# Cross attention moved inside the mLSTM stage of a hybrid encoder layer, a head's output transposed later, x read back later

## What was changed

Four things move; the arithmetic is the same except that some buffers are shared.

1. The cross attention stage and its border disappear. Its memory part goes into the mLSTM stage. ScalarE normalises mem behind the first four raw pieces, TensorE does the transposes behind projections 5 and 7, and the keys, their sums and the values behind projections 17 to 27. Keys now use one bank (2) and the sums one bank (3), so the keys of head 1, 2 and 3 wait for VectorE's product of the head before, which VectorE does behind its evictions 4, 7 and 10.
2. The query part goes into the last head's slot and is cut in two. First `raw`, `sq`, `stat`, `inv`, `qn` run for all 16 blocks between the four groups of outputs, and the normalised queries are kept. Behind head 3's transposes the second part makes scores, softmax and values for 16 blocks with two sets of banks. The weights of the third and fourth query head are issued by POOL behind its sums of groups 2 and 3.
3. In every slot `norm_y` and `y_out` of the head before move behind the scans and behind the first group of outputs.
4. In the merge the first three blocks of x are read behind units 5, 10 and 15.

```diff
@@ sp_merge
             if tb == 3:
                 sp.wait_ge(*G["cadd"].at("end", b, 0))
+            else:
+                sp.wait_ge(*G["pgm"].at(b, 5 * (tb + 1)))
             sp.dma_start(out=xT[:, tb], in_=xs_d[b, tb]).then_inc(*G["xin%d" % tb].done("m", b, by=16))
@@ pool_mlstm
+        for hd in range(4):
+            if hd >= 2:
+                pool.wait_ge(*G["ckr"].at(b, hd - 2))
+            pool.dma_start(out=c_wk[hd % 2], in_=wck_d[hd]).then_inc(*G["ckw%d" % (hd % 2)].done(b, hd, by=16))
+            if hd == 1:
+                pool.dma_start(out=c_wv, in_=wcv_d).then_inc(*G["cwcv"].done(b, by=16))
         for hd in range(4):
+            if hd == 3:
+                for n in range(2):
+                    pool.dma_start(out=c_w[n], in_=wst_d[8 + n]).then_inc(*G["cw%d" % n].done(b, n, by=16))
...
                 pool.tensor_tensor(out=hg, in0=hg, in1=m_ht[g % 2], op=ALU.add).then_inc(*G["mh"].done(b, hd, g))
+                if hd == 3 and g >= 2:
+                    pool.wait_ge(*G["cqr"].at(b, (g - 2) * 4 + 3))
+                    pool.dma_start(out=c_w[g - 2], in_=wst_d[8 + g]).then_inc(*G["cw%d" % (g - 2)].done(b, g, by=16))
@@ pe_mlstm
+        def mem_k(hd):
+            pe.wait_ge(*G["ckw%d" % (hd % 2)].at(b, hd))
+            if hd == 0:
+                pe.wait_ge(*G["cev"].at(b, 1))
+                pe.wait_ge(*G["msilu"].at(b, 0, 14))
+            else:
+                pe.wait_ge(*G["ckt"].at(b, hd - 1))
+            for kc in range(8):
+                i = pe.matmul(out=bank(2, 256), lhsT=c_wk[hd % 2][:, kc, :], rhs=c_mT[:, kc, :], start=(kc == 0), stop=(kc == 7))
+            i.then_inc(*G["ckr"].done(b, hd))
...
+        def raw(i):
+            hd, tb = CIT[i]
+            if tb == 0:
+                pe.wait_ge(*G["cw%d" % (hd % 2)].at(b, hd))
+            if i >= 2:
+                pe.wait_ge(*G["cqn"].at(b, i - 2))
...
+        MEM = {5: (mem_tr, 0), 7: (mem_tr, 1), 17: (mem_k, 0), 18: (mem_stat, 0), 20: (mem_k, 1), 21: (mem_stat, 1), 22: (mem_v, 0),
+               23: (mem_k, 2), 24: (mem_stat, 2), 25: (mem_v, 1), 26: (mem_k, 3), 27: (mem_stat, 3)}
...
             i.then_inc(*G["mvo"].done(b, n))
+            if n in MEM:
+                MEM[n][0](MEM[n][1])
...
             pe.wait_ge(*G["mvc"].at(b))
             states(0)
-            if hd:
-                y_out(hd - 1)
             states(1)
...
             fill(9, 10, 11)
+            if hd == 3:
+                raw(0)
+                raw(1)
             outputs(0)
+            if hd:
+                y_out(hd - 1)
+            if hd == 3:
+                for i in range(3):
+                    stat(i)
+                    raw(i + 2)
+                outputs(1)
...
@@ act_mlstm, before the exponentials of the gates
+        mem_norm(0)
+        mem_norm(1)
         act.wait_ge(*G["gcc"].at(b))
@@ act_mlstm, last slot
+                for i in range(3):
+                    inv(i)
+                    sq(i + 2)
+                squares(3, 0)
...
@@ dve_mlstm
+            if tt in (4, 7, 10, 13):
+                hd = (tt - 4) // 3
+                dve.wait_ge(*G["crs"].at(b, "k", hd))
+                dve.scalar_tensor_tensor(out=c_kT[:, hd, :], in0=bank(2, 256), scalar=vcol(V_CXK), in1=c_krs[hd % 2], op0=ALU.mult,
+                                         op1=ALU.mult).then_inc(*G["ckt"].done(b, hd))
...
-            if hd:
-                norm_y(dve, b, hd - 1)
             for i_ in range(15):
...
+            if hd:
+                norm_y(dve, b, hd - 1)
             for g in range(4):
...
+                if hd == 3:
+                    for i in range(3 * g, 3 * g + 3):
+                        qn(i)
```

More of the change, by code:

```diff
@@ new lines, in mem_stat, with mem_v @@
+        def mem_stat(hd):
+            pe.wait_ge(*G["csq"].at(b, "k", hd))
+            if hd:
+                pe.wait_ge(*G["cln"].at(b, "k", hd - 1))
+            else:
+                pe.wait_ge(*G["msilu"].at(b, 0, 15))
+            pe.matmul(out=bank(3, 256), lhsT=ones_b, rhs=c_ksq[hd % 2], start=True, stop=True).then_inc(*G["cks"].done(b, hd))
+        def mem_v(kt):
+            if kt == 0:
+                pe.wait_ge(*G["cwcv"].at(b))
+                pe.wait_ge(*G["cev"].at(b, 1))
+            for kc in range(8):
+                i = pe.matmul(out=bank(kt), lhsT=c_mT[:, kc, kt * 128:(kt + 1) * 128], rhs=c_wv[:, kc, :], start=(kc == 0),
+                              stop=(kc == 7))
+            i.then_inc(*G["cvm"].done(b, kt))
@@ new lines, in raw @@
+        def raw(i):
[4 more added lines that the diff above has]
+                pe.wait_ge(*G["cqn"].at(b, i - 2))
+            else:
+                pe.wait_ge(*G["mev"].at(b, 3, RAW[6 + i]))
+            for kc in range(8):
+                m = pe.matmul(out=bank(i % 2), lhsT=c_w[hd % 2][:, kc, :], rhs=hT[:, kc, tb * 512:(tb + 1) * 512], start=(kc == 0),
+                              stop=(kc == 7))
+            m.then_inc(*G["cqr"].done(b, i))
@@ new lines, in stat @@
+        def stat(i):
+            pe.wait_ge(*G["csq"].at(b, "q", i))
+            if i >= 2:
+                pe.wait_ge(*G["cl1"].at(b, i - 2))
+            else:
+                pe.wait_ge(*G["myt"].at(b, 2, i))
+            pe.matmul(out=bank(2 + i % 2), lhsT=ones_b, rhs=c_sq[i % 2], start=True, stop=True).then_inc(*G["cqs"].done(b, i))
+        MEM = {5: (mem_tr, 0), 7: (mem_tr, 1), 17: (mem_k, 0), 18: (mem_stat, 0), 20: (mem_k, 1), 21: (mem_stat, 1), 22: (mem_v, 0),
+               23: (mem_k, 2), 24: (mem_stat, 2), 25: (mem_v, 1), 26: (mem_k, 3), 27: (mem_stat, 3)}
@@ L1416, in dve_mlstm @@
         i.then_inc(*G["geu"].done(b))
+        for kt in range(2):
+            dve.wait_ge(*G["crs"].at(b, "m", kt))
+            dve.tensor_scalar(out=c_mn[:, kt, :], in0=c_mt[:, kt, :], scalar1=c_ss[:, 4 + kt:5 + kt], scalar2=None,
+                              op0=ALU.mult).then_inc(*G["cnrm"].done(b, kt))
         dve.wait_ge(*G["geu2"].at(b))
@@ L1487, in norm_y @@
         i.then_inc(*G["my"].done(b, hd))
+    CIT = [(hd, tb) for hd in range(4) for tb in range(4)]
     def sp_cross(sp, b):
```

395 lines of the change are left out of this document (182 added, 213 removed).

## What the kernel has to compute

```python
h = rmsnorm(x, norm_mix[l])
aq, ak, av, mq, mk, mv, mo, mif, cq, gts = jnp.split(h @ w_in[l], split_pts, axis=-1)
...
# mixer B: mLSTM, 4 heads of 128, chunks of 128, forward and backward
h_f = mlstm_chunkwise(q_m, k_m, v_m, li_f, jax.nn.log_sigmoid(fp_f))
h_b = fl(mlstm_chunkwise(fl(q_m), fl(k_m), fl(v_m), fl(li_b), fl(jax.nn.log_sigmoid(fp_b))))
hm = (h_f + h_b).transpose(0, 2, 1, 3)                                  # [B,S,H,d]
hm = hm * lax.rsqrt(jnp.mean(hm * hm, axis=-1, keepdims=True) + EPS)
hm = hm.reshape(b, s, ML_WIDTH) * ml_out_gain[l].astype(jnp.float32)
y_ml = (hm * jax.nn.sigmoid(mo.astype(jnp.float32))).astype(x.dtype)    # [B,S,512]
# mixer C: cross-attention into memory tokens, 4 heads of 128
cq = rmsnorm(cq.reshape(b, s, CX_HEADS, CX_HEAD_DIM), cx_q_gain[l]) * (CX_HEAD_DIM ** -0.5)
ck, cv = jnp.split(rmsnorm(mem, norm_mem[l]) @ w_mem_kv[l], 2, axis=-1)
ck = rmsnorm(ck.reshape(b, mlen, CX_HEADS, CX_HEAD_DIM), cx_k_gain[l])
cv = cv.reshape(b, mlen, CX_HEADS, CX_HEAD_DIM)
p = jax.nn.softmax(jnp.einsum('bqhd,bkhd->bhqk', cq, ck).astype(jnp.float32), axis=-1)
y_cx = jnp.einsum('bhqk,bkhd->bqhd', p.astype(cv.dtype), cv).reshape(b, s, CX_WIDTH).astype(x.dtype)
# merge
merged = (g[:, :, 0] * (y_att @ w_br_att[l]) + g[:, :, 1] * (y_ml @ w_br_ml[l])
          + g[:, :, 2] * (y_cx @ w_br_cx[l]))
x = x + merged @ w_out[l]
```

## The kernel as it stood

| | before |
|---|---|
| median of three runs | 4632.97 us |
| the profiled execution, and its span on the slowest core (core 5) | 4630.0 us, 4628.2 us |
| spans of the cores | 4601.5 to 4628.2 us |
| granted clock of the cores | 0.915 to 0.920 |
| busy: TensorE, VectorE, ScalarE, POOL | 83%, 39%, 29%, 30% |
| mLSTM stage, sequence 0 | about 1048 to 1336 us |
| cross attention, sequence 0 | about 1336 to 1460 us |
| merge, sequence 0: first matmul | 1481.4 us |
| mLSTM, cross attention, first merge matmul, sequence 1 | about 3361, 3651, 3788.2 us |

### One profiled run, no edit

How to read it: one execution, slowest core, us unless ns; L and a number is a source line. 1 busy time by engine, 2 the same in 40 slices (tenths; PEclk the granted TensorE clock), 3 DMA queues, 4 the chain that set the end, 5 groups by cost and what they waited for, 6 DMA issues and landing times.

```text
span 4628.2 us, 56203 instructions; the slowest of 8 cores (4601.5 to 4628.2 us)
## 1 busy us (share of the span) xinstructions
PE 3838.0 (83%) x20276; PEld 1851.8 (40%) x20276; DVE 1807.7 (39%) x2547; ACT 1345.3 (29%) x2199; POOL 1380.3 (30%) x1346
## 2 busy tenths in 40 slices
PE   3999788878645997999839997988787569979997
PEld 1444355444322443444314443554443224434443
DVE  3121567763432334121431215677634324331214
ACT  2101245552434222101221012455524342221012
POOL 4100496841210132100441004968412101321004
PEclk9999899979868998999969998999798689989998
DMA  3312533301013552313333125332010135423124
GB/s 98 52 26 40 133 96 80 74 30 28 10 35 81 85 81 43 54 24 47 81 121 54 27 40 133 96 80 75 29 28 10 35 84 94 78 35 58 23 45 111
DMA packets 114510, 284.24 MB, mean 61 GB/s; under 512 B 11584, under 2 KB 24256, under 8 KB 109376
## 3 DMA queue, kind: packets, MB, share of 16 engines
q0 software_dynamic: 82656, 160.76, 22.0%
q1 hardware_dynamic: 31584, 119.88, 7.5%
HBM read 407.77 MB, written 33.55 MB: 95 GB/s over the span
## 4 chain that ended last, share of the span: by engine, by line
PE 69%; DVE 10%; issue 8%; ACT 5%; DMA 4%; POOL 3%; DVEq 1%; ACTq 0%; POOLq 0%; SPq 0%
PE ps L499 26%; PE ps L659 7%; PE ps L512 7%; PE ps L530 5%; PE ps L952 4%; PE ps L654 4%; PE ps L963 3%; PE ps L1174 3%; PE ps L1216 2%; DVE arena L393 1%; PE ps L1544 1%; DVE arena L403 1%; PE ps L1162 1%; DVE arena L1075 1%; DVE arena L1100 1%
## 5 line engine op out<-in xcount | busy, mean ns | idle before, releaser
L499 PE MATMUL ps<-arena 128*128 128x512 bf16 x5632 | 1225.2, 381 | 47.3 <-DMA arena<-w2a 37.2
L499 PEld LDWEIGHTS ps<-arena 128*128 128x128 bf16 x5632 | 552.6, 98 | 719.2 <-issue 60.3
L570 DVE TENSOR_TENSOR arena<-ps,arena 128x1024 bf16<-128x1024 f32 x176 | 215.5, 1225 | 1019.2 <-ACT arena L549 1019.2
L549 ACT ACTIVATE arena<-ps 128x1024 bf16<-128x1024 f32 x176 | 180.2, 1024 | 1327.1 <-PE ps L499 1327.1
L952 PE MATMUL ps<-arena 128*128 128x512 bf16 x1536 | 377.7, 393 | 51.7 <-SPq L339 36.5
L898 POOL TENSOR_TENSOR arena<-arena 128x512 bf16<-128x512 f32 x192 | 350.2, 1845 | 40.2 <-ACT arena L1029 35.7
L1100 DVE SCALAR_TENSOR_TENSOR arena<-ps,arena 128x512 f32<-128x512 f32 x384 | 268.2, 743 | 230.5 <-ACT arena L1011 176.6
L659 PE MATMUL ps<-arena 128*128 128x512 bf16 x1536 | 348.3, 380 | 0.0
L512 PE MATMUL ps<-arena 128*128 128x512 bf16 x1408 | 309.6, 383 | 10.6 <-DVE arena L570 10.6
L530 PE MATMUL ps<-arena 128*128 128x512 bf16 x1408 | 305.8, 379 | 3.9 <-DMA arena<-w2b 2.1
L384 POOL TENSOR_TENSOR arena<-arena 128x512 f32<-128x512 f32 x192 | 258.5, 1373 | 50.5 <-ACT arena L370 50.2
(11 more groups left out here) (175 smaller groups left out, 4422.3 us busy)
## 6 DMA issues: line engine op xcount, KB each, us to landing
arena<-rope SPq DMA_DIRECT2D x96, 512.0 KB, 3.9
arena<-wst POOLq DMA_DIRECT2D x120, 256.0 KB, 4.1
arena<-w1a POOLq DMA_DIRECT2D x88, 256.0 KB, 4.9
arena<-w2a POOLq DMA_DIRECT2D x88, 256.0 KB, 4.7
arena<-w1b POOLq DMA_DIRECT2D x48, 352.0 KB, 4.7
arena<-w2b POOLq DMA_DIRECT2D x48, 352.0 KB, 4.6
arena<-x SPq DMA_DIRECT2D x8, 2048.0 KB, 18.9
xs<-arena SPq DMA_DIRECT2D x8, 2048.0 KB, 6.7
```

The source lines that it names most:

```text
L499: i = pe.matmul(out=bank(b0 + gu * 2 + n), lhsT=f_w[j % 3][:, gu, kc, :], rhs=hT[:, kc, t0:t0 + 512], start=(kc == 0), stop=(kc == 7))
L570: dve.tensor_tensor(out=f_act[:, j % 11, th * 1024:(th + 1) * 1024], in0=banks(b0 + 2, 2), in1=f_sg[m % 2], op=ALU.mult).then_inc(*G["ffre ...
```

## Expected

TensorE matmuls bound the long dense stages, hand-overs the stretch this change touches. Two sequences at +3.2 and the merge at -27.0 gave -20.6: 4609.4 us, 4612 on the median's footing, range 4572 to 4652.

## On the chip

The kernel needs nearly the same time, 0.37% less.

The changed kernel takes 0.9963 of the time before, 95% interval 0.9950 to 0.9976: 17 us less, where 20.6 were forecast. Its profiled execution took 4616.6 us, its span on the slowest core (core 3) is 4614.9 us. The page shows almost the picture of before, TensorE at 84% and the clock of the cores at 0.920 to 0.923 instead of 0.915 to 0.920; a gain of 17 us cannot be read from it. (Some executions of every kernel here are slowed down on one die or on both; all times and ratios leave those out, and `a_before_x_later`, `d_after_weights_earlier` and `fg_after_keys_norm_later` had too few others for an interval and `k_after_states_wait` had none, so that it is read from the unaffected cores of its trace.)

A forecast was written before the change was run, and what follows sets the result against it.

The forecast's parts named there:

- x back later: Merge start: first weights land in 4.7 us without x beside them, gaining 15.5 and 11.5, 27.0 us together.
- the merge gives little: Rival, chance 0.12: first merge weights need 10 us even alone and later x blocks delay units; 4632 us, no change.
- Start: mLSTM stage start: mem rows move beside the small gate weights on POOL's queue, costing +1.5 us a sequence.
- memory norm: Ahead of the first SiLU on ScalarE: 3.4 us of wait plus 2.6 of half clock, +6.0 a sequence.
- Value stretch: Memory part among the value projections: 8.3 us of TensorE work plus 6.3 of new waits, +14.6 a sequence.
- Slots 1 and 2: mLSTM slots of heads 1 and 2: transposing the previous head's output later gains 5.5 us a slot, 11.0 together.
- -6.2, and about -0.9 because TensorE no longer falls to half clock: Slots 1 and 2: products and transposes leave the place before the state scans, and the 5 us stop goes.
- the products move behind the scans, beside POOL's state products: Slots 1 and 2: new place of VectorE's 16 normalising products, also beside the first output matmuls; no cost given.
- +1.6: Slots 1 and 2: convolution waits for ScalarE's copy of the transposed head, half of 2.12 us plus the transposes.
- Last slot: Last head's slot with the query part: 7.9 us gained a sequence, ending at 1452.0 instead of 1459.9.
- full clock through the chain: First rival, chance 0.22: query chain keeps full clock, a block stays 4.91 us, 15.4 less a sequence; 4581 us.
- Half clock from end to end: Second rival, chance 0.18: last slot at half clock, a block 6.6 us, 19.3 more a sequence; 4651 us.

The follow-up runs named there:

- a_before_x_later: The kernel before, with only the first three x blocks of a merge issued behind units 5, 10 and 15: 4609.2 and 4600.8 us against a median of 4638.1.
- d_after_weights_earlier: The changed kernel with GpSimd issuing the weights of the third and fourth query head one group of outputs earlier: 4613.4 us, one run.
- fg_after_keys_norm_later: The changed kernel with keys of heads 1 to 3 one projection later, memory norm behind all sixteen pieces, mem rows after the gate weights: 4601.6 us, one run.
- k_after_states_wait: The changed kernel with GpSimd's last two state products waiting for VectorE's normalising products: slots 1 and 2 54.0 and 41.7 us instead of 50.9 and 39.4, trace only.
- b_before_out_later: The kernel before, with only a head's normalising products, transposes and copies moved later into the next slot: ratio 0.9966, interval 0.9921 to 1.0011.
- l_placed_further: The changed kernel with query chain reordered, query weights earlier, keys and memory norm later, and three more placements of query products, head outputs and copies: ratio 0.9710.
- h_after_extra_matmuls: The changed kernel with six unused matmuls added in each of query blocks 1 to 13 of the last slot: ratio 0.9900 to the kernel before.

## Afterwards

### Why the prediction was right, and where it was not

The sum of +3.2 a sequence for the mLSTM and the cross attention and -27.0 for the merge stands against +5.3 / +8.0 and -27.4 on the median core. The forecast held because its largest term was exact, not because all of them were, and partly by luck: slots 1 and 2 fell 5.3 and 6.3 us a sequence short of it, and 3.2 and 1.5 of that came back at the start, in slot 0 (0.6 and 0.7, which the forecast did not count) and in the last slot.

1. **x back later: right.** Forecast 15.5 and 11.5, measured 15.3 and 12.1 (27.8 together in `a_before_x_later`). On the profiled core the first weights landed in 6.23 and 4.66 us, once over the 6 that I had set. No branch unit waited for the weight set issued beside an x block. What I had not counted is a longer wait for the output projection's weights, 4.9 us more over both sequences on the profiled core, while the merge of the median core took 0.8 and 0 us more. The rival "the merge gives little" is out.
2. **Start.** Forecast 1.5 for the gate weights; it was 2.9 and 2.2 on the median core (3.6 on the profiled one). Forecast 6.0 for the memory norm, measured 3.4 from the first gate matmul to the first gate projection. The SiLU's wait grew by 2.4 and not by 3.4: the norm takes 3.35 us of ScalarE, but ScalarE had been idle there before, 0.53 us for VectorE and 0.17 for TensorE. The half clock that I forecast behind the stop came in 12 of 16 places, in the convolution behind the SiLU; up to the next convolution it cost up to 2.9 us, 1.7 in the median, and nothing on the profiled core. Two errors of opposite sign: 7.5 forecast, 6.9 / 6.0 measured.
3. **Value stretch: right,** 14.6 forecast and measured, with three waits of 1.93 for the 2.1 assumed. `fg_after_keys_norm_later` shows that they were not needed.
4. **Slots 1 and 2: wrong in size.** Forecast -5.5 each, measured -2.5 / -2.1 and -3.2 / -2.6. Two terms failed. The first is "-6.2, and about -0.9 because TensorE no longer falls to half clock": on the median core the first outputs came 5.2 and 5.7 us earlier, not 7.1. Waits of 0.1 to 0.5 us for the scans, which the transposes had covered, now show, and the first ten convolution matmuls of the slot still run at half clock. In 30 of 32 slots they took 3.7 to 4.0 us, where the kernel before had 2.4 to 3.5 behind its 5 us stop and 2.33 is full clock. In slot 2 of the slowest cores (TensorE's timeline, before and changed):

```profile
1258.07 3.42 PE L1162 MATMUL ps<-arena 128*128 128x512 bf16 x10
```

```profile
1270.27 3.81 PE L1184 MATMUL ps<-arena 128*128 128x512 bf16 x10
```

The second is "the products move behind the scans, beside POOL's state products", to which I gave no price, with "+1.6" behind it. Behind the first outputs 3.1 us were added: 1.20 for the products, which contention makes 1.2 us longer (`k_after_states_wait`), 1.05 for the transposes and 0.91 for ScalarE's copy. By its own terms, half of 2.12 and the transposes, the +1.6 should have been some 2.1. `b_before_out_later` shows the same -2.3 and -2.6 without anything else of the change. `l_placed_further`, which takes the copies out of the convolutions' way, gets 2 us a slot back.

5. **Last slot: right within 2 us.** Forecast -7.9, measured -9.9 / -7.2. On the profiled core, from block to block it is 4.85 to 6.54 us where no outputs stand between, 6.0 on average as forecast, the DMA stop is 7.65 us with the 5 us of lateness that `d_after_weights_earlier` removes, and the second part runs at 2.12 us a block for 2.3 forecast, 3 us of the last slot (ScalarE's timeline of the changed kernel):

```profile
1434.34 1.00 ACT L1608 ACTIVATE arena<-ps 128x1024 bf16<-128x1024 f32 x1
...
1436.46 1.00 ACT L1608 ACTIVATE arena<-ps 128x1024 bf16<-128x1024 f32 x1
```

The rivals: full clock through the chain is what `h_after_extra_matmuls` and `l_placed_further` show to be possible, worth 15 us a sequence in `h_after_extra_matmuls`, as the first rival said, and it was not the state of this kernel. Half clock from end to end did not come: the last slot's mean clock was 0.72 and 0.75. In the changed kernel stops of 2.53 to 2.74 us were followed by groups of 1.9 and of 3.5 us. The Trainium skill, TensorE: Matmul & The Clock Gate, section "HAM oscillation — how this bites in real kernels", ties the fall to DMA waits that are long against the bursts; the rows of this case put it behind stops for VectorE of this length too, and the measurement decides.

The chances are added up loosely: four fifths of the forecast's 0.48 and the first rival's 0.22 make 0.60, not 0.63.

The prediction said of the query chain that its order was unchanged and took the 4.91 us as given. That was true for the forecast, and hid the largest gain: one exchange in that order is worth 28 us a sequence, of which about 8, an estimate from the busy times above, are the clock that it gives back.

### What to carry to other kernels

When stages are joined, cut both traces at common instructions and price each stretch: here a net gain of 17 us was 32 us from two added lines and a loss of 15 from the rest. Where no engine is full, look at what stands between two uses of a bank before pricing the instructions; an order that lets a second block's hand-overs run beside the first can halve the time of a block. In such a chain less work on TensorE is not less time: moving the score matmuls out let the clock fall (0.98 in the earlier trace rows, 0.67 in the changed kernel's window), and adding unused matmuls brought it back (0.93).

### What was unexpected of the hardware

- Sixteen VectorE products in SBUF took 5.47 us with GpSimd's two products (1.7 us) beside them and 4.29 alone.
- A stop of 3.49 us, the same to 0.01 us in 16 places, was followed by ten matmuls at full clock (2.32 us) in four of them and by slower ones (3.2 to 4.4 us) in twelve. One core's trace does not tell what the clock does.
- 156 unused matmuls of 512 columns, 39.7 us of TensorE work, made the changed kernel 29 us faster.
- The first weight sets of a merge, issued as three 2 MB blocks of x leave, were waited for 16 to 22 us, and 4 to 6 without them.
